# Expert weights of the last pair: the second half of w2 in one sweep of 1024 columns instead of two of 512

## The chip, the cores and the metric

The kernel runs on one core of one Trainium2 chip. The metric is the device time of one execution in microseconds (us). Five engines take part: TensorE (PE; its weight loads are PEld), VectorE (DVE), ScalarE (ACT), GpSimd (POOL) and SyncE (SP), which here issues the loads. Each runs its own instruction list and waits for the others on semaphores. The core's 16 DMA engines move the weights from HBM into SBUF.

## The reference

One transformer layer on 256 tokens of 2048 channels, all in fp32. The change lies in the last stage, the mixture of experts, its merge and the last layer norm:

```python
for e in range(N_EXPERTS):                                  # 16
    he = jax.nn.silu(xt @ w1[i, e]) * (xt @ w3[i, e])       # 2048 -> 1024
    moe = moe + combine[:, e:e + 1] * (he @ w2[i, e])       # 1024 -> 2048
ple = jax.nn.sigmoid(x @ w_ple_gate[i]) * (p[i] @ w_ple[i])
x = layer_norm(ALPHA * x + moe.reshape(B, S, D) + ple, ln2_g[i], ln2_b[i])
```

Each expert's w1, w3 and w2 are 8 MB, so the 16 experts need 400 MB of weights; a token uses two experts.

## The kernel before, in words

**Pairs of experts.** The experts are taken two at a time, in 8 pairs. For each expert up to 64 tokens are gathered into slots, so that a pair fills 128 partitions. A pair has 24 steps: 16 "up" steps (w1 and w3, L1198) and 8 "down" steps (w2). A step consumes one item of 2 MB (16 KB in each partition, two experts together for w2), and its last matmul raises `weights_used`. Items lie in a rotation of six buffers, so that the load of an item waits for the step six before it.

**The down step of the last pair.** For all pairs but the last a down item is 128 rows of both experts' w2 at the full width of 2048 columns. The last pair is different. Its items are listed in `LAST_W2` (L151): each entry is (first column, width, first block of 128 rows, number of blocks). Before the change the first four items are the columns 0 to 1023, two row blocks each; the next two are columns 1024 to 1535, four row blocks each; the last two are columns 1536 to 2047, four row blocks each. A contiguous piece of HBM is so 4 KB in the first four items and 2 KB in the last four. I call the items s0 to s7. The last one, s7, comes in two halves with semaphores of their own (`last_in`). An item is 8 matmuls of fp32, which the profile counts as 16.

**Panels.** The 2048 output columns are four panels of 512. Once a panel's w2 is through, five things follow. ACT scales it by the routing weight into `y_high` (L861). DVE makes the remainder `y_low` (L1781). PE spreads the slots back over the 256 tokens with a one-hot matrix, two products for each half of the tokens (`panel_done`, L1263 and L1264). DVE adds the result to the sum, takes the statistics for the layer norm and multiplies by the gain (L1850, L1852, L1856), for both halves of the tokens. The last panel is short: ACT copies it (L863), and PE spreads it in plain fp32 (L1266). After the last panel's sums come the variances, the root on ACT, a turn of the small columns on PE (L1276), the shifts (L1281), the last products (L1893 on DVE, L887 on ACT), and the stores.

**Order.** It is written out by hand, engine by engine. In PE's list `panel_done(0)` and `panel_done(1)` stand behind s4, `panel_done(2)` behind s6 and `panel_done(3)` behind s7. DVE's list takes the panels in turn: remainder, then for each token half add, statistics, gain. It makes the remainders of panels 0 and 1 first, that of panel 2 behind the six-operation groups of panels 0 and 1.

Of the kernel before, what the change touches and what calls it, by code (L numbers as in the profile page):

```python
# [27 lines left out]
PANEL = 512  # L28
# [23 lines left out]
UPS = 16  # L52
STEPS = UPS + W1C
# [94 lines left out]
    return 16 * sum(transfers(N_ITEMS + m) for m in range(STEPS) if ITEM_SLOT[N_ITEMS + m] == ITEM_SLOT[n])  # L148


LAST_W2 = [(0, 2 * PANEL, 2 * c, 2) for c in range(4)] + [(PANEL * j, PANEL, 4 * c, 4) for j in (2, 3) for c in range(2)]  # L151


def item_at(*item):
# [39 lines left out]
def build(nc, x, p, w_in, w_pa, w_pb, w_o, attn_sinks, relb_table, ln1_g, ln1_b, w_router, b_router,  # L194
          w1, w3, w2, w_ple, w_ple_gate, ln2_g, ln2_b, t5_table, square, bucket, out):
    with ExitStack() as ctx:
# [3 lines left out]
        def sem(name):  # L200
            return ctx.enter_context(nc.semaphore(name))
# [146 lines left out]
        weights_used = sem("weights_used")  # L348
# [78 lines left out]
        def wide(a):  # L427
            return a.rearrange("q a b -> q (a b)")
# [20 lines left out]
        def _(sp):  # L449
# [105 lines left out]
            def pair_loads(pair, i, steps=STEPS, between=0):  # L555

                for u in range(steps):
                    sp.wait_ge(weights_used, i * STEPS + ((GATED + 1 + between) * STEPS + u - RING_LOOP + 1))
                    load_step(N_ITEMS + u, pair, u)
# [14 lines left out]
            pair_loads(NPAIR - 1, n_rest, UPS)  # L574
            for c, (c0, width, k0, nk) in enumerate(LAST_W2):
                u = UPS + c
                sp.wait_ge(weights_used, n_rest * STEPS + ((GATED + 1) * STEPS + u - RING_LOOP + 1))
                parts = ((0, nk),) if c < len(LAST_W2) - 1 else ((0, nk // 2), (nk // 2, nk))
                for half, (a, b) in enumerate(parts):
# [38 lines left out]
        def _(act):  # L618
# [207 lines left out]
            def pair_steps(it, panel=None, last=False):  # L826
                if it is FIRST:
                    act.wait_ge(weights_used, 6)
                    x1_hi(range(8))
                    act.wait_ge(x1_ready, 2)  # L830
                    act.wait_ge(p_ps, 1)
                    act.copy(wide(PH), PS[:, 4, :]).then_inc(hi_ready, 1)
                    act.activation(spare[:, 2:3], epst[:, :], ACT.Silu)
                if last:
                    act.wait_ge(ln2_in, 16 * 6)
                    act.copy(ln2_rows, ln2_raw).then_inc(rows_hi, 1)
                    act.copy(every_row, every_row32).then_inc(rows_hi, 1)
                silu(it, 0)
                if last:
                    for j in range(NP_):  # L840
                        act.wait_ge(g_ps, j + 1)
                        act.copy(ln2_gain[:, PANEL * j:PANEL * (j + 1)], PS[:, B_Y4 + j, :]).then_inc(g_ready, 1)
                if panel is not None:
                    for n in range(GATE_UNITS):
                        gate_hi(panel, n)
                act.wait_ge(ht_ps, it(2, 1))
                act.copy(HT[:, 0:4, :].rearrange("q k s -> q (k s)"), PS[:, B_H1, :]).then_inc(ht_act, 1)
                if panel is not None:
                    act.wait_ge(units_used, U_MOE + GATE_UNITS * panel + 16)
                    if panel >= 1:  # L850
                        act.wait_ge(ple_added, panel)
                    act.activation(sig, PS[:, 4:6, :], ACT.Sigmoid, scale=1.0 / ALPHA).then_inc(sig_ready, 1)
                    act.activation(spare[:, 3 + panel:4 + panel], epst[:, :], ACT.Silu)
                silu(it, 1)
                if last:
                    ct_copy(it)
                    act.wait_ge(ct_ready, it(1, 1))
                    for j in range(NP_):
                        act.wait_ge(weights_used, it(STEPS, UPS + (4, 4, 6, 8)[j]))
                        if j < NP_ - 1:  # L860
                            act.activation(y_high(j), PS[:, B_Y4 + j, :], ACT.Identity, scale=wslot[:, 0:1]).then_inc(y_hi, 1)  # L861
                        else:
                            act.activation(Y[:, PANEL * j:PANEL * (j + 1)], PS[:, B_Y4 + j, :], ACT.Identity, scale=wslot[:, 0:1]).then_inc(y_last, 1)  # L863
                    return
                gathered_copy(it, 1, 0)
                ct_copy(it)
                act.wait_ge(weights_used, it(STEPS, STEPS))
                act.wait_ge(ct_ready, it(1, 1))
                for j in range(NP_):
                    act.activation(y_high(j), PS[:, B_Y4 + j, :], ACT.Identity, scale=wslot[:, 0:1]).then_inc(y_hi, 1)  # L870
# [21 lines left out]
        def _(pe):  # L892
# [59 lines left out]
            for n in range(4 * K_KVA, 4 * K_Q):  # L952
# [7 lines left out]
                for h in range(2):  # L960
                    k = 2 * n + h
                    for v in range(2):
                        c = UNIT // 2 * h + P * v
# [89 lines left out]
            for s in range(34):  # L1053
# [10 lines left out]
                if s < 32:  # L1064
                    j, c = s // 4, s % 4
# [185 lines left out]
            def last_w2(it):  # L1251

                def panel_done(j):
                    if j == 0:
                        pe.wait_ge(ct_ready, it(1, 1))
                    if j < NP_ - 1:
                        pe.wait_ge(y_lo, it(4, j + 1))
                    else:
                        pe.wait_ge(y_last, 1)
                    for t in range(TT):  # L1260
                        o, c = PS[:, (B_Y4 if t == 0 else 0) + j, :], CTR[:, P * t:P * t + P]
                        if j < NP_ - 1:
                            pe.matmul(o, c, y_high(j), start=True, stop=False)  # L1263
                            pe.matmul(o, c, y_low(j), start=False, stop=True).then_inc(sum_ps, 1)  # L1264
                        else:
                            pe.matmul(o, c.bitcast(F32), Y[:, PANEL * j:PANEL * (j + 1)], start=True, stop=True).then_inc(sum_ps, 1)  # L1266

                def gained_sum(j):

                    pe.wait_ge(gained, 2 * j + (2 if j < NP_ - 1 else 1))  # L1270
                    pe.matmul(PS[:, B_Y4 + j, :], ident[:, :], acc[:, 1, PANEL * j:PANEL * (j + 1)], start=True, stop=False,
                              skip_group_check=True)

                def turn_columns(t):
                    pe.wait_ge(cols_ready, t + 1)
                    pe.transpose(PS[0:LN2_ROWS, 3, P * t:P * t + P],  # L1276
                                 ln2_cols[:, t].rearrange("q b c -> q (b c)")[:, 0:LN2_ROWS].bitcast(F32), ident[:, :]).then_inc(cols_ps, 1)

                def shifted(t, j):
                    pe.wait_ge(turned_ready, t + 1)  # L1280
                    pe.matmul(PS[:, B_Y4 + j if t else j, :], ln2_turned[:, P * t:P * t + P], ln2_rows[:, PANEL * j:PANEL * (j + 1)],  # L1281
                              start=(t == 0), stop=True, skip_group_check=True).then_inc(shift_ps[t], 1)

                pe.wait_ge(g_ready, NP_)
                for s, (c0, width, k0, nk) in enumerate(LAST_W2):
                    if s < len(LAST_W2) - 1:
                        pair_arrived(it, None, UPS + s)
                    for q in range(nk):
                        if s == len(LAST_W2) - 1 and q % (nk // 2) == 0:
                            pe.wait_ge(last_in[q // (nk // 2)], 32)  # L1290
                        for j in range(width // PANEL):
                            for e in range(2):
                                w = item_kn(step_of(it, None, UPS + s), width, CW * e, CW)
                                mm = pe.matmul(PS[SLOTS * e:SLOTS * e + SLOTS, B_Y4 + c0 // PANEL + j, :],  # L1294
                                               hidden(k0 + q, e), w[:, q, PANEL * j:PANEL * j + PANEL],
                                               start=(k0 + q == 0), stop=(k0 + q == W1C - 1), skip_group_check=True)
                    mm.then_inc(weights_used, 1)
                    if s == 1:
                        spread_matrix(it, True)
                    if s == 4:  # L1300
                        panel_done(0)
                        panel_done(1)
                    if s == 6:
                        panel_done(2)
                panel_done(3)
                for j in range(3):
                    gained_sum(j)
                turn_columns(0)
                for j in range(3):
                    shifted(0, j)  # L1310
                gained_sum(3)
                turn_columns(1)
                for j in range(NP_):
                    shifted(1, j)
                shifted(0, 3)
# [600 lines left out]
```

## Time and profile before

| | |
|---|---|
| time, median of 3 runs | 1641.68 us (1641.51 to 1642.26) |
| time of the profiled execution | 1643.27 us |
| its span | 1641.5 us |
| PE, PEld busy | 94%, 55% |
| DVE, ACT, POOL busy | 37%, 29%, 4% |
| HBM read | 535.55 MB |
| mean granted clock of TensorE | 0.991 |

The span is the time from the first to the last recorded event; what lies around it is 1643.27 - 1641.5 = 1.8 us. PE is called busy for 94% of the span, but busy matmuls are pipelined and their ends modelled: from the page's 40 slices the DMA engines stand at nine tenths or more from slice 19 to slice 39, so that in the second half of the kernel the weights are what arrives last.

### The profile page before, as it was taken

The numbers are of one execution on the slowest core, as the hardware profiler recorded it, in microseconds if no ns is written. First come the engines' busy times: TensorE is split into PE (matmuls) and PEld (weight loads), VectorE is DVE, ScalarE is ACT, GpSimd is POOL, SyncE is SP. The second block draws the span as 40 slices with busy tenths as digits, with TensorE's granted clock in tenths as the row PEclk, the third lists the DMA queues.
The fourth block names the chain that finished last, engine by engine and source line by source line (L and its number), as shares of the span: only waits on it lengthen the run. The fifth ranks groups of instructions, "written<-read, shape, count | busy, mean of one in ns | idle before, by whom it ended". The sixth has DMA issues, their size and how long they took to land.

```text
span 1641.5 us, 18206 instructions
## 1 busy us (share of the span) xinstructions
PE 1549.3 (94%) x7418; PEld 897.8 (55%) x7418; DVE 603.1 (37%) x1133; ACT 469.1 (29%) x901; POOL 71.6 (4%) x78
## 2 busy tenths in 40 slices
PE   9999999999999999998999999899899879889877
PEld 7888877777788887343453453454444233233222
DVE  5555566666676665312222121211211201101105
ACT  4444455555555443111121120120120010011001
POOL 1100023322100000000000000000000000000000
PEclk9999999999999999999999999999999999999999
DMA  9855544454485746899999999999999999999996
GB/s 338 281 184 179 189 163 138 155 203 140 135 294 185 282 170 240 329 421 423 421 417 424 421 422 418 423 422 419 417 424 425 427 424 426 428 423 424 428 414 233
DMA packets 108555, 538.82 MB, mean 328 GB/s; under 512 B 7662, under 2 KB 10414, under 8 KB 77494
## 3 DMA queue, kind: packets, MB, share of 16 engines
q1 hardware_dynamic: 106892, 531.32, 82.0%
q0 software_dynamic: 1152, 4.24, 0.7%
q10 hardware_dynamic: 432, 2.16, 0.4%
q8 instruction: 55, 0.90, 0.2%
q14 instruction: 24, 0.20, 0.0%
HBM read 535.55 MB, written 2.15 MB: 328 GB/s over the span
## 4 chain that ended last, share of the span: by engine, by line
PE 75%; DMA 22%; DVE 1%; issue 1%; SPq 1%; ACT 0%; POOL 0%; ACTq 0%; DVEq 0%
PE PS L928 37%; PE PS L1198 16%; DMA ring<-in_w 14%; PE PS L1213 10%; DMA QKT<-in_w 8%; PE PS L1175 4%; PE PS L1020 1%; PE PS L1041 1%; PE PS L1031 1%; PE PS L965 1%; PE PS L1294 1%; SPq L581 1%; PE PS L950 0%; PE PS L940 0%; PE PS L1222 0%
## 5 line engine op out<-in xcount | busy, mean ns | idle before, releaser
L928 PE MATMUL PS<-W,XH 128*128 128x512 f32 x1536 | 482.2, 395 | 0.0
L1409 DVE TENSOR_TENSOR W<-ring,W 128x512 fp32r<-128x512 f32 x392 | 271.8, 700 | 191.4 <-ACT W L628 188.1
L928 PEld LDWEIGHTS PS<-W,XH 128*128 128x128 f32 x1536 | 284.8, 189 | 75.8 <-issue 16.1
L628 ACT CAST W<-ring 128x512 fp32r<-128x512 f32 x392 | 242.3, 621 | 229.0 <-PE PS L928 225.2
L928 PE MATMUL PS<-W,XL 128*128 128x512 f32 x768 | 300.3, 391 | 0.0
L1198 PE MATMUL PS<-ring,gates 128*64 128x512 f32 x1120 | 259.4, 609 | 34.3 <-DMA ring<-in_w 34.0
L1198 PEld LDWEIGHTS PS<-ring,gates 128*64 128x64 f32 x1120 | 77.9, 140 | 197.1 <-issue 144.7
L1198 PE MATMUL PS<-QKT,gates 128*64 128x512 f32 x704 | 160.7, 602 | 17.0 <-DMA QKT<-in_w 16.8
L928 PEld LDWEIGHTS PS<-W,XL 128*128 128x128 f32 x768 | 144.7, 188 | 30.9
L1213 PE MATMUL PS<-ring,gates 128*64 128x512 f32 x496 | 110.9, 594 | 5.4 <-issue 2.5
L1198 PEld LDWEIGHTS PS<-QKT,gates 128*64 128x64 f32 x704 | 48.4, 138 | 116.8 <-issue 88.9
L1778 DVE TENSOR_TENSOR gates<-PS,gates 128x512 f32<-128x512 f32 x16 | 11.1, 692 | 222.4 <-PE PS L1198 221.0
L928 PE MATMUL PS<-W,gates_too 128*128 128x512 f32 x384 | 88.9, 390 | 0.0
L1213 PE MATMUL PS<-QKT,gates 128*64 128x512 f32 x352 | 79.3, 595 | 4.3 <-DMA QKT<-in_w 2.7
L1781 DVE SCALAR_TENSOR_TENSOR PT_too<-PS,rden,gates_too 128x512 fp32r<-128x512 f32 x16 | 11.3, 747 | 193.7 <-ACT gates_too L870 175.6
L928 PEld LDWEIGHTS PS<-W,gates_too 128*128 128x128 f32 x384 | 71.6, 188 | 14.7
L612 POOL TENSOR_SCALAR S<-S,rden 128x128 f32<-128x128 f32 (+1 forms) x64 | 62.0, 979 | 312.3 <-DVE rden L1485 312.3
L1213 PEld LDWEIGHTS PS<-ring,gates 128*64 128x64 f32 x496 | 35.2, 137 | 72.0 <-issue 69.1
L1770 DVE TENSOR_TENSOR X<-PS,X 128x512 f32<-128x512 f32 x56 | 36.1, 686 | 77.7 <-PE PS L1245 77.7
L1175 PEld LDWEIGHTS PS<-gates,biasB 128*128 128x128 f32 x512 | 58.3, 192 | 11.5 <-issue 11.4
L1175 PE MATMUL PS<-gates,biasB 128*128 128x128 f32 x512 | 61.2, 278 | 0.0
L1714 DVE TENSOR_TENSOR W<-ring,W 128x512 fp32r<-128x512 f32 x36 | 23.8, 689 | 82.7 <-ACT W L797 82.7
(270 smaller groups left out, 1024.1 us busy)
## 6 DMA issues: line engine op xcount, KB each, us to landing
ring<-in_w SPq DMA_DIRECT2D x70, 2048.0 KB, 17.3
QKT<-in_w SPq DMA_DIRECT2D x44, 2048.0 KB, 17.1
ring<-in_w SPq DMA_DIRECT2D x70, 1024.0 KB, 14.2
ring<-in_w_in SPq DMA_DIRECT2D x66, 1024.0 KB, 5.3
QKT<-in_w SPq DMA_DIRECT2D x48, 1024.0 KB, 14.4
XH_too<-in_w SPq DMA_DIRECT2D x10, 2048.0 KB, 24.7
ring<-in_w_o SPq DMA_DIRECT2D x16, 1024.0 KB, 5.1
ring<-in_w_pa SPq DMA_DIRECT2D x8, 1024.0 KB, 5.4
```

What stands on the lines that cost most here:

```text
L581: sp.dma_start(item_kn(N_ITEMS + u, width, CW * e, CW)[:, a:b, :], rows(w2[0][NE - 2 + e], k0 + a, b - a, c0, width)).then_inc(experts_in[ ...
L612: last = pool.tensor_scalar(S[:, s % 2, sub, 0:kt * P], S[:, s % 2, sub, 0:kt * P], rden[:, s % 2, sub:sub + 1], None, ALU.mult)
L628: act.copy(WH[:, n % UBUF, :], slot(d)[:, UNIT * q:UNIT * q + UNIT]).then_inc(wh_ready, 1)
L928: mm = pe.matmul(ps[:, t, :], a, b, start=(first and q == 0 and i == 0), stop=(last and q == count - 1 and i == 2), skip_group_check=True)
L965: mm = pe.matmul(PS[:, 2 * P_KVA + v, 0:SEQ], a, b, start=(k == 0 and i == 0), stop=(k == KT - 1 and i == 2))
L1020: mm = pe.matmul(PS[:, B_LOGIT + sub, 0:keys], QKT[h, 8 * br + i, P * t:P * t + P], rhs, start=True, stop=True)
L1175: mm = pe.matmul(o[:, k, :], Z[:, t, P * k:P * k + P], OH[:, t, :, :].rearrange("q e s -> q (e s)"), start=(k % 4 == 0 and t == 0), stop=( ...
L1198: mm = pe.matmul(PS[SLOTS * f:SLOTS * f + SLOTS, (B_H1, B_H3)[m] + e, :], XG[:, 4 * q + i, SLOTS * e:SLOTS * e + SLOTS], w[:, i, PANEL * f ...
L1213: mm = pe.matmul(PS[SLOTS * e:SLOTS * e + SLOTS, B_Y4 + j, :], hidden(c, e), w[:, e, PANEL * j:PANEL * j + PANEL], start=(c == 0), stop=(c ...
L1409: dve.tensor_tensor(WL[:, n % UBUF, :], slot(d)[:, UNIT * q:UNIT * q + UNIT], WH[:, n % UBUF, :].bitcast(F32), ALU.subtract).then_inc(wl_r ...
L1714: dve.tensor_tensor(WL[:, u % UBUF, :], item_slot(k)[:, UNIT * (n % 8):UNIT * (n % 8) + UNIT], WH[:, u % UBUF, :].bitcast(F32), ALU.subtra ...
L1770: dve.tensor_tensor(a, PS[:, B_Y4 + j, :], a, ALU.add).then_inc(acc_written, 1)
```

## The change

The four items of the columns 1024 to 2047 are cut like those of the columns 0 to 1023: two row blocks of 1024 columns each. All of the last pair's w2 is then in pieces of 4 KB. Since panels 2 and 3 are now complete at the same time, after s7, `panel_done(2)` moves behind s7, and ACT waits for s7 before it scales panel 2.

```diff
-LAST_W2 = [(0, 2 * PANEL, 2 * c, 2) for c in range(4)] + [(PANEL * j, PANEL, 4 * c, 4) for j in (2, 3) for c in range(2)]
+LAST_W2 = [(2 * PANEL * h, 2 * PANEL, 2 * c, 2) for h in range(2) for c in range(4)]
@@
                     for j in range(NP_):
-                        act.wait_ge(weights_used, it(STEPS, UPS + (4, 4, 6, 8)[j]))
+                        act.wait_ge(weights_used, it(STEPS, UPS + (4, 4, 8, 8)[j]))
@@
                     if s == 4:
                         panel_done(0)
                         panel_done(1)
-                    if s == 6:
-                        panel_done(2)
+                panel_done(2)
                 panel_done(3)
```

On PE the place is the end of the program. L1294 is a down step of the last pair (ring and QKT are the buffers of s6 and s7), L1263 and L1264 are the four products of panel 2, L1266 those of panel 3. Before:

```order
L1294 MATMUL PS<-ring,gates 64x512 [waits experts_in2]
L1294 MATMUL PS<-ring,gates 64x512 x7
L1257 REGISTER_ALU
L1263 MATMUL PS<-gates_too 128x512 [waits y_lo]
L1264 MATMUL PS<-gates_too 128x512
L1263 MATMUL PS<-gates_too 128x512
L1264 MATMUL PS<-gates_too 128x512
L1294 MATMUL PS<-QKT,gates 64x512 [waits last_in0]
L1294 MATMUL PS<-QKT,gates 64x512 x3
L1294 MATMUL PS<-QKT,gates 64x512 [waits last_in1]
L1294 MATMUL PS<-QKT,gates 64x512 x3
L1266 MATMUL PS<-gates,gates_too 128x512 [waits y_last]
```

The same place in the changed kernel:

```order
L1294 MATMUL PS<-ring,gates 64x512 [waits experts_in2]
L1294 MATMUL PS<-ring,gates 64x512 x7
L1294 MATMUL PS<-QKT,gates 64x512 [waits last_in0]
L1294 MATMUL PS<-QKT,gates 64x512 x3
L1294 MATMUL PS<-QKT,gates 64x512 [waits last_in1]
L1294 MATMUL PS<-QKT,gates 64x512 x3
L1257 REGISTER_ALU
L1263 MATMUL PS<-gates_too 128x512 [waits y_lo]
L1264 MATMUL PS<-gates_too 128x512
L1263 MATMUL PS<-gates_too 128x512
L1264 MATMUL PS<-gates_too 128x512
L1266 MATMUL PS<-gates,gates_too 128x512 [waits y_last]
```

The four products of panel 2 have moved from between s6 and s7 to behind s7, directly ahead of those of panel 3. The number of matmuls is the same.

DVE's list is the same in both but for line numbers. In it, the remainder of panel 2 (L1781) and its six operations stand ahead of the sums of panel 3, which end with the first L1607:

```order
L1781 SCALAR_TENSOR_TENSOR gates_too<-PS,rden,gates_too 128x512 [waits y_hi]
L1849 REGISTER_ALU
L1850 TENSOR_TENSOR X<-PS,X 128x512 [waits sum_ps]
L1852 BN_STATS stats<-X 128x6 [waits acc_written]
L1856 TENSOR_TENSOR X<-X,XL_too 128x512 [waits g_ready]
L1849 REGISTER_ALU
L1850 TENSOR_TENSOR X<-PS,X 128x512 [waits sum_ps]
L1852 BN_STATS stats<-X 128x6 [waits acc_written]
L1856 TENSOR_TENSOR X<-X,XL_too 128x512 [waits g_ready]
L1849 REGISTER_ALU
L1850 TENSOR_TENSOR X<-PS,X 128x512 [waits sum_ps]
L1852 BN_STATS stats<-X 128x6 [waits acc_written]
```

So nothing has moved on DVE; what these rows wait for is now later. The loads on SP keep their number and their 1 MB (512 KB for the halves of s7).

## Rows read from the trace of the kernel before

**Rows 1.** The page's chain that ended last, by engine.

```profile
PE 75%; DMA 22%; DVE 1%; issue 1%; SPq 1%; ACT 0%; POOL 0%; ACTq 0%; DVEq 0%
```

**Rows 2.** Busy time by stretch; columns named in the first row, GB/s last.

```profile
core 0: us, PE busy (x) PEld busy (x) DVE busy (x) ACT busy (x) POOL busy (x), PEclk, DMA share, GB/s
1555.00:1576.00 21.00, 16.05 (x72) 5.00 (x74) 0.00 (x0) 1.18 (x2) 0.00 (x0) 1.00 1.00 427
1580.00:1596.00 16.00, 12.90 (x62) 4.62 (x64) 2.28 (x10) 0.68 (x3) 0.00 (x0) 1.00 1.03 410
1602.00:1616.00 14.00, 11.50 (x52) 4.00 (x48) 6.98 (x11) 1.94 (x3) 0.00 (x0) 1.00 1.05 387
1617.00:1621.00 4.00, 4.00 (x19) 1.43 (x16) 1.76 (x3) 0.00 (x0) 0.00 (x0) 1.00 0.67 255
```

**Rows 3.** Timeline of PE, items s1 to s7: start, length, work, wait before it.

```profile
1590.31 3.65 PE L1294 MATMUL PS<-QKT,gates 128*64 128x512 f32 x16 [0.47 <-DMA QKT<-in_w]
...
1595.43 3.65 PE L1294 MATMUL PS<-ring,gates 128*64 128x512 f32 x16 [0.75 <-DMA ring<-in_w]
1600.55 3.65 PE L1294 MATMUL PS<-QKT,gates 128*64 128x512 f32 x16 [1.47 <-DMA QKT<-in_w]
1605.97 3.65 PE L1294 MATMUL PS<-XH_too,gates 128*64 128x512 f32 x16 [1.77 <-DMA XH_too<-in_w]
1609.55 0.50 PE L1263 MATMUL PS<-gates_too 128*128 128x512 f32 x1
...
1611.62 3.65 PE L1294 MATMUL PS<-ring,gates 128*64 128x512 f32 x16
1616.76 3.65 PE L1294 MATMUL PS<-ring,gates 128*64 128x512 f32 x16 [1.49 <-DMA ring<-in_w]
1620.35 0.50 PE L1263 MATMUL PS<-gates_too 128*128 128x512 f32 x1
...
1621.47 3.65 PE L1294 MATMUL PS<-QKT,gates 128*64 128x512 f32 x16
```

**Rows 4.** The loads of s7 (L581), issued from 1608 us on.

```profile
L581 SPq DMA_DIRECT2D QKT<-in_w x3: 464/1313/2647, 1607.6 to 1610.8; - x3
...
DMA to landing us min/median/max: 11.1/11.5/11.7
```

**Rows 5.** Timeline of a full panel's steps, panels 0 and 1.

```profile
1604.25 1.26 ACT L861 ACTIVATE gates_too<-PS,rden 128x512 fp32r<-128x512 f32 x2 [8.84 <-PE PS L1294]
1604.97 1.41 DVE L1781 SCALAR_TENSOR_TENSOR PT_too<-PS,rden,gates_too 128x512 fp32r<-128x512 f32 x2 [18.08 <-ACT gates_too L861]
...
1610.33 0.69 DVE L1850 TENSOR_TENSOR X<-PS,X 128x512 f32<-128x512 f32 x1 [3.95 <-PE PS L1264]
...
1612.26 0.68 DVE L1850 TENSOR_TENSOR X<-PS,X 128x512 f32<-128x512 f32 x1
...
1614.18 0.68 DVE L1850 TENSOR_TENSOR X<-PS,X 128x512 f32<-128x512 f32 x1
...
1618.02 0.74 DVE L1781 SCALAR_TENSOR_TENSOR gates_too<-PS,rden,gates_too 128x512 fp32r<-128x512 f32 x1
...
1621.11 0.69 DVE L1850 TENSOR_TENSOR X<-PS,X 128x512 f32<-128x512 f32 x1 [2.35 <-PE PS L1264]
```

**Rows 6.** Timeline behind s7: the last panel and what ends the kernel.

```profile
1625.17 0.69 ACT L863 ACTIVATE gates<-PS,rden 128x512 f32<-128x512 f32 x1 [9.16 <-PE PS L1294]
...
1625.91 1.98 PE L1266 MATMUL PS<-gates,gates_too 128*128 128x512 f32 x4 [0.79 <-ACT gates L863]
...
1627.07 0.69 DVE L1850 TENSOR_TENSOR X<-PS,X 128x512 f32<-128x512 f32 x1 [2.03 <-PE PS L1266]
...
1627.73 2.74 PE L1271 MATMUL PS<-X,ident 128*128 128x512 f32 x6
...
1631.04 0.30 PE L1276 MATMUL PS<-ident,XL 128*66 128x128 f32 x1 [0.57 <-DVE XL L1862]
...
1633.97 1.43 PE L1281 MATMUL PS<-W,XL 66*128 66x512 f32 x5 [0.35 <-ACT XL L884]
```

**Rows 7.** Busy time by stretch behind the last matmul, columns as in rows 2.

```profile
1638.00:1639.00 1.00, 0.00 (x0) 0.00 (x0) 0.00 (x0) 0.00 (x0) 0.00 (x0) 1.00 1.02 406
1639.00:1640.00 1.00, 0.00 (x0) 0.00 (x0) 0.00 (x0) 0.00 (x0) 0.00 (x0) 0.58 1.02 410
```

## The prediction

> **What bounds the kernel now.** I read four views, from the coarse to the fine. The page's chain [rows 1] says 75% PE and 22% DMA, which says little of the last 60 us. The stretches [rows 2] come next. They show the transfers at 427 GB/s while w1 and w3 arrive, at 410 GB/s in the stretch of the 4 KB pieces of w2, and at 387 GB/s in that of the 2 KB pieces; in the last 4 us they fade to 255 GB/s, some of the 16 engines being done before others. The third view is PE's timeline of the last pair [rows 3]. Items s2, s3, s4 and s6 begin when their transfer lands. Starts lie 5.12 us apart for 4 KB pieces (1590.31, 1595.43, 1600.55). From s3 at 1600.55 to s6 at 1616.76 it is 16.21 us for three items of 2 KB pieces, 5.40 us each. Both agree with the rates: 2.097 MB / 410 GB/s = 5.11 us, / 387 GB/s = 5.42 us.
>
> Behind s6 the bound changes. Its matmuls start at 1616.76, panel 2's four products start at 1620.35, s7's matmuls at 1621.47 without a wait in front, and they end at 1621.47 + 3.65 = 1625.12, which I call T. When did s7's data land? The last of its loads was issued at 1610.8 and such loads land 11.1 to 11.7 us later [rows 4], so at 1621.9 to 1622.5. PE wants the second half of s7 at 1621.47 + 3.65/2 = 1623.3. So T is set by PE's work behind s6's landing, with the last landing about 1 us from being late.
>
> The fourth view is the timeline behind T [rows 6]: ACT 1625.17, PE 1625.91, the first sum of panel 3 on DVE at 1627.07 = T + 1.95, and from there a chain of DVE, ACT and PE to the end in which nothing waits for DMA until the stores.
>
> **Part 1: 4 KB instead of 2 KB pieces (s4 to s7).** Gain. s3 lands as before. With the pace of the 4 KB rows s6 starts at 1600.55 + 3 x 5.12 = 1615.91 instead of 1616.76: 0.85 us earlier. Bounds: nothing gained if the pace stays at 5.40; and if the pieces ran at w1's 427 GB/s (4.91 us an item), 16.21 - 14.73 = 1.48 us. I take 0.85, since the 410 GB/s row has the same width, matrix and buffers. The loads' waits for buffers don't change, and SP is ahead by 11 us or more [rows 4]. The eight products of panels 0 and 1 stand between s4 and s5 as before and take 1611.62 - 1609.55 = 2.07 us; s5 then starts at 1605.67 + 3.58 + 2.07 = 1611.3, 0.5 us behind its landing at 1610.79, and ends before s6 lands. That costs nothing.
>
> **Part 2: panel 2's products leave the place between s6 and s7.** 1621.47 - 1620.35 = 1.12 us less on PE ahead of T [rows 3]. s6 then takes 1620.35 - 1616.76 = 3.59 us and s7 3.65 us, so T' = 1615.91 + 3.59 + 3.65 = 1623.15. The other limit is the last landing: s6's plus one item, 1615.91 + 5.12 = 1621.03, plus half of s7's matmuls, 1.83: 1622.86. PE's own work still decides, by 0.3 us, and T' is 1625.12 - 1623.15 = 1.97 us earlier. From the landings of rows 4 less 4 x 0.28 = 1.1 us, the last half would land at 1620.8 to 1621.4, and T' would be at most 1623.2. The two ways agree. With no gain in pace the landing stays at 1622.2 (1616.76 + 5.40) and T' = 1624.0, both ways again.
>
> **Part 3: all of panel 2 now stands behind T.** Loss. This work used to lie in time in which PE and DVE waited for s7: DVE had been idle for 2.35 us when it began the first sum of panel 2 at 1621.11 [rows 5]. ACT, DVE and PE have to hand it on in turn:
> - ACT starts at T + 0.05 (1625.17 against 1625.12), and DVE's remainder starts 0.72 us after ACT (1604.25 to 1604.97): T + 0.77.
> - The remainder takes 0.74 us (1618.02) and PE starts 0.05 us after its releaser (1625.86 to 1625.91): T + 1.56.
> - From panel 0's first product (1609.55) to the first sum on DVE (1610.33) is 0.78 us: T + 2.34.
> - A token half takes 1.92 us on DVE (1612.26 to 1614.18: add, statistics, gain). Two of them: T + 6.18.
>
> Only then comes the first sum of panel 3, at T + 1.95 before. The tail behind T grows by 6.18 - 1.95 = 4.23 us. Bounds: DVE alone needs the six operations, 3.84 us, so that is the least even if ACT and PE cost nothing more than they did. For the most I take the handover of the last panel, where 1.21 us pass from ACT's end (1625.86) to DVE's sum (1627.07) instead of the 0.05 + 0.78 us used here: 4.6 us.
>
> What is queued behind the moved products: `panel_done(3)`. ACT's copy of panel 3 ends near T + 1.4, PE is through with panel 2's products at about T + 1.56 + 1.12 = T + 2.7, and the first sum of panel 3 could start 1.16 us later (1625.91 to 1627.07), at T + 3.8. DVE asks for it at T + 6.18, so this is covered by 2.3 us. The six passes of L1271 took 2.74 us and ended 0.57 us ahead of L1276 [rows 6]; the third pair now waits for panel 2's gain, just at T + 6.2, and is over at T + 7.1, against T + 10.1 for L1276. Covered too. Behind the first sum of panel 3 every step is the same.
>
> **The sum.** -0.85 (pace) - 1.12 (products out of the way) + 4.23 (panel 2 behind the end) = +2.26 us. For the profiled execution: 1643.27 + 2.26 = 1645.5 us, span 1643.8. It ran 1.6 us above the median of the runs shown, 1641.68, so that the forecast for the median is 1643.9 us: slower by 0.14%. A measurement of this kernel can tell about 0.2% from no change, which is 3.3 us. The forecast lies inside that.
>
> **Rivals.**
>
> A. The pace doesn't change with the piece. s6 lands at 1616.76, T' = 1616.76 + 3.59 + 3.65 = 1624.0, and only 1.12 us are gained: +3.1 us, 1644.8. Against it stands the step from 387 to 410 GB/s in rows 2, with the piece as what differs. For it: those rows lie 20 us apart, and the fade at the end [rows 2] need not shrink. The Trainium skill, "DMA: Bandwidth & Descriptors", section Specifications, sets the least transfer for line rate at 512 B; by that rule 2 KB pieces are at full rate already, and this rival is what it gives. The rows above do not agree with it here: 387 against 410 GB/s. Chance 12%.
>
> B. The end falls on the slower side, by over 0.2%: TensorE's clock falls in the longer tail. In the rows the clock is granted at 1.00 (2.4 GHz) until 1639 and at 0.58 in the next microsecond, a fall to the 1.2 GHz level [rows 7], after PE's last matmul at 1633.97 + 1.43 = 1635.4: some 3.7 us of idleness. The change makes PE idle from about T + 7.1 to T + 10.1, 3.0 us, where it was idle for 0.57 us. If the clock falls there, the PE work from L1276 at 1631.04 to the first shift of L1281 at 1633.97, at most 2.9 us, is on the path and may double: +2.3 + 2 to 2.9, 1646.0 to 1646.8. It decides only if the idle stretch reaches the 3.7 us seen. Against it: 3.0 is short of that. Chance 8%.
>
> C. The pace gains much more. If all eight items of 4 KB came at 4.91 us, which needs s0 to s3 to have been held back by the smaller pieces queued behind them, s6 would start 1600.55 - 3 x 0.21 + 3 x 4.91 = 1614.65, T' = 1621.9: +4.23 - 3.2 = +1.0, 1642.7. The rows speak against it: s1 to s3 were at 5.12 already with 4 KB pieces. Chance 6%.
>
> D. Panel 2 isn't on the path behind T (DVE takes panel 3 first, or its tail has slack): -1.97 us, 1639.7. DVE's order, which takes panel 2's six operations first, excludes the one, and the gapless DVE rows behind 1627.07 the other. Chance 4%.
>
> **How the numbers follow.** The forecast has 70%, A 12%, B 8%, C 6%, D 4%. The predicted time is that of the likeliest, 1643.9. Its own spread is 4.23 with 3.84 to 4.6 and the pace's gain with 0 to 1.48, so 1642.9 to 1645.1. The range for 8 in 10 takes in A and C: 1642.4 to 1645.3. Slower by over 0.2%, above 1645.0, hold B (8%), half of A, where a last landing at the late end of rows 4, 1622.5, makes T' 1624.3 and the sum +3.4 (6%), and the upper edge of the forecast's own spread (6%): 20%. Faster by over 0.2%, below 1638.4, would need D with some of C: 3%. The rest, 77%, lies within 0.2%.
>
> **What would show each step.** In the changed kernel's profile: the stretch of s4 to s6 at 408 to 412 GB/s, and the starts of s3 to s6 5.12 us apart, for part 1. s7's first matmul directly behind s6's last one, 3.6 us after s6's start, and T near 1623.2, for part 2. For part 3: DVE idle from its last work on panel 1 until about T + 0.8, then L1780, a wait of 0.8 us for PE, six operations in 3.85 us, and the first sum of panel 3 at T + 6.2. A granted clock of 1.00 until the last matmul rules out B. I would be wrong at the root if the first sum of panel 3 came before T + 5, or if the item starts stayed 5.40 us apart.

## The result, and the profile after

The changed kernel takes 1645.46 us in the median of 14 runs (1644.09 to 1646.31) against 1641.95 us for the kernel before in 14 runs beside it (1640.80 to 1644.03). The ratio of the two is 1.0018, with a 95% interval of 1.0011 to 1.0025: some 3.0 us slower. The forecast was +2.26 us on a median of 1641.68. On that median the ratio gives 1644.6 us, inside the range (1642.4 to 1645.3) and in its upper part. The two medians by themselves lie 3.5 us apart, and 1645.46 is just above the range. The profiled execution of the changed kernel took 1644.5 us, with a span of 1642.7 us.

The page of the changed kernel says as little as that of before about the last 60 us (the chain by engine, compare [rows 1]):

```profile
PE 75%; DMA 22%; DVE 1%; issue 1%; SPq 0%; ACT 0%; POOL 0%; DVEq 0%
```

The stretches say more. First the transfers, stretch by stretch, with the columns of [rows 2] (GB/s last):

```profile
1580.00:1596.00 16.00, 12.99 (x64) 4.61 (x62) 2.27 (x10) 0.68 (x3) 0.00 (x0) 1.00 1.03 410
1598.00:1612.00 14.00, 11.32 (x50) 4.32 (x52) 4.66 (x8) 1.27 (x2) 0.00 (x0) 1.00 1.03 410
...
1628.00:1630.00 2.00, 1.08 (x2) 0.25 (x2) 1.93 (x4) 0.29 (x1) 0.00 (x0) 1.00 0.00 0
1630.00:1632.00 2.00, 0.22 (x1) 0.11 (x1) 1.83 (x8) 0.29 (x1) 0.00 (x0) 1.00 0.00 0
1632.00:1634.00 2.00, 1.65 (x6) 0.98 (x6) 1.90 (x8) 0.26 (x1) 0.00 (x0) 1.00 0.00 0
1634.00:1636.00 2.00, 1.65 (x5) 0.89 (x4) 1.61 (x3) 0.51 (x2) 0.00 (x0) 0.50 0.11 43
```

Two things are to be seen. The pace of 410 GB/s no longer drops to 387 in the second stretch: the 4 KB pieces do what was expected of them. The pages count the pieces too, 2048 packets fewer for the same bytes (before, then changed); the 8.4 MB of s4 to s7 are 4096 pieces of 2 KB or 2048 of 4 KB:

```profile
DMA packets 108555, 538.82 MB, mean 328 GB/s; under 512 B 7662, under 2 KB 10414, under 8 KB 77494
DMA packets 106507, 538.82 MB, mean 328 GB/s; under 512 B 7662, under 2 KB 10414, under 8 KB 75446
```

And the granted clock, third from the end, reads 0.50 in the last stretch, while PE is at work there (1.65 of 2 us). Before, it was 1.00 (2.4 GHz) up to the last matmul, which ended at 1635.40:

```profile
1635.00:1636.00 1.00, 0.40 (x2) 0.00 (x0) 0.49 (x1) 1.00 (x3) 0.00 (x0) 1.00 0.93 381
```

Next the timeline of PE in the changed kernel, the rows that answer to [rows 3] and [rows 6]:

```profile
1599.22 3.65 PE L1294 MATMUL PS<-QKT,gates 128*64 128x512 f32 x16 [1.47 <-DMA QKT<-in_w]
1604.34 3.65 PE L1294 MATMUL PS<-XH_too,gates 128*64 128x512 f32 x16 [1.47 <-DMA XH_too<-in_w]
...
1614.54 3.65 PE L1294 MATMUL PS<-ring,gates 128*64 128x512 f32 x16 [0.93 <-DMA ring<-in_w]
1618.03 3.60 PE L1294 MATMUL PS<-QKT,gates 128*64 128x512 f32 x16
1623.20 0.50 PE L1263 MATMUL PS<-gates_too 128*128 128x512 f32 x1 [1.57 <-DVE gates_too L1780]
...
1625.95 3.13 PE L1271 MATMUL PS<-X,ident 128*128 128x512 f32 x6
1631.78 0.30 PE L1276 MATMUL PS<-ident,XL 128*66 128x128 f32 x1 [2.69 <-DVE XL L1861]
...
1634.92 2.50 PE L1281 MATMUL PS<-W,XL 66*128 66x512 f32 x5 [0.35 <-ACT XL L884]
```

s3 to s6 is 15.32 us (16.21 before), s7 follows s6 directly, and T, the end of s7, is 1618.03 + 3.60 = 1621.63. Then comes what was hidden before: PE waits 1.57 us for panel 2's remainder, and later 2.69 us for the small columns (0.57 before). The last five shifts take 2.50 us instead of the 1.43 us of [rows 6].

DVE and ACT in the same kernel show the handover in turn and the six operations ahead of panel 3 (the answer to [rows 5]):

```profile
1621.68 0.69 ACT L861 ACTIVATE gates_too<-PS,rden 128x512 fp32r<-128x512 f32 x1 [17.49 <-PE PS L1294]
...
1622.40 0.75 DVE L1780 SCALAR_TENSOR_TENSOR gates_too<-PS,rden,gates_too 128x512 fp32r<-128x512 f32 x1 [5.94 <-ACT gates_too L861]
1623.97 0.69 DVE L1849 TENSOR_TENSOR X<-PS,X 128x512 f32<-128x512 f32 x1 [0.82 <-PE PS L1264]
...
1625.90 0.68 DVE L1849 TENSOR_TENSOR X<-PS,X 128x512 f32<-128x512 f32 x1
...
1627.82 0.68 DVE L1849 TENSOR_TENSOR X<-PS,X 128x512 f32<-128x512 f32 x1
```

Panel 3's first sum is the row at 1627.82, T + 6.19.

**A common ruler.** The changed kernel reaches s3 1.33 us earlier than the kernel before (1599.22 against 1600.55), and already issues its loads of w_o 1.4 us earlier, at 499.32 us instead of 500.74. Both kernels are the same there. In the eight profiles of this study s3 starts between 1598.03 and 1600.55, and nothing ahead of it was changed in any of them. Most of the difference goes with the clock near 440 us: the mean granted clock from 436 to 448 us is 0.72 in the two executions that issue the first load of w_o last (500.74 and 500.26 us), 0.86 in five (499.18 to 499.36) and 1.00 in the one that issues it first (498.45, the mixed cut). I therefore split each execution from s3 on, all in us:

| kernel | s3 to s6 | s3 to T | T to panel 3's first sum | from there to the end | s3 to the end |
|---|---|---|---|---|---|
| before | 16.21 | 24.57 | 1.95 | 14.43 | 40.95 |
| changed | 15.32 | 22.41 | 6.19 | 14.88 | 43.48 |
| changed, again | 15.35 | 22.43 | 6.20 | 15.50 | 44.13 |
| changed, idle filled | 15.33 | 22.42 | 6.20 | 14.41 | 43.03 |
| move alone | 16.21 | 23.31 | 6.19 | 16.10 | 45.60 |
| move alone, idle filled | 16.24 | 23.34 | 6.19 | 14.41 | 43.94 |
| pieces alone | 15.35 | 23.71 | 1.95 | 14.39 | 40.05 |
| mixed cut | 15.64 | 24.01 | 1.95 | 14.41 | 40.37 |

Each number is a difference of two starts or ends in the timelines (the end is the span). The experiments below explain the last six rows.

### The profile page after: what moved, and what is told of

The parts are those of the page before. It is cut to its first block, busy times and chain, and to the rows that moved or that the text cites. A ratio compares the mean times of both kernels' runs of the same rounds, so it can differ in the third digit from the quotient of the medians.

```text
span 1642.7 us, 18205 instructions
## 1 busy us (share of the span) xinstructions
PE 1547.5 (94%) x7418; PEld 897.0 (55%) x7418; DVE 603.3 (37%) x1133; ACT 469.2 (29%) x901; POOL 71.7 (4%) x78
## 3 DMA queue, kind: packets, MB, share of 16 engines
q0 software_dynamic: 1152, 4.24, 0.7%
q10 hardware_dynamic: 432, 2.16, 0.4%
## 4 chain that ended last, share of the span: by engine, by line
PE 75%; DMA 22%; DVE 1%; issue 1%; SPq 0%; ACT 0%; POOL 0%; DVEq 0%
PE PS L928 37%; DMA ring<-in_w 19%; PE PS L1198 16%; PE PS L1213 11%; PE PS L1175 4%; DMA QKT<-in_w 2%; PE PS L1020 1%; PE PS L1041 1%; PE PS L1031 1%; PE PS L965 1%; PE PS L1294 1%; DMA ring<-in_w_in 1%; SPq L581 0%; PE PS L1222 0%; PE PS L940 0%
```

## The experiments

The times of one kernel scatter by 2 to 5 us between executions, so that the ratio of each experiment has an interval of about +-0.09%, 1.5 us. The splits above come from one profiled execution each; they are far finer for what repeats, and tell little of what varies.

**1. The changed kernel again.** No edit.

> The changed kernel once more, as the common measure for the three others. T is the end of the last w2 matmul, s3 the start of item s3. Theory 1 (pace, moved products, panel 2 behind the end, and a clock that falls in the longer idle stretch): T at s3 + 22.4, first sum of panel 3 at T + 6.2, TensorE's granted clock at 0.5 before the last shifts; 2.3 to 3.0 us slower than before. Rival 2 (the fall of the clock was one execution's accident): clock at 1.00 until the last matmul, and about 2.0 us slower.

Measured: ratio to before 1.0022 (1.0013 to 1.0032), median 1646.32 against 1642.33 us. T at s3 + 22.43, first sum at T + 6.20. The clock fell again, and earlier (stretches of this execution, clock third from the end):

```profile
1630.00:1632.00 2.00, 0.39 (x2) 0.20 (x2) 1.85 (x10) 0.56 (x2) 0.00 (x0) 1.00 0.00 0
1632.00:1633.00 1.00, 1.00 (x4) 0.78 (x5) 0.93 (x3) 0.00 (x0) 0.00 (x0) 0.92 0.00 0
1633.00:1634.00 1.00, 1.00 (x2) 0.18 (x1) 0.98 (x2) 0.00 (x0) 0.00 (x0) 0.50 0.00 0
```

```profile
1631.26 0.30 PE L1276 MATMUL PS<-ident,XL 128*66 128x128 f32 x1 [2.69 <-DVE XL L1861]
```

PE's L1276 started at 1631.26 here. A mean of 0.92 over the microsecond from 1632 on puts the fall at 1632.84, which is 1.6 us behind it; in the first profile it fell at 1634.0, 2.2 us behind. The whole tail was 15.50 us instead of 14.88. The fall was no accident of one execution, but its place shifts. The central ratio, +3.6 us, is above the 2.3 to 3.0 I had expected; the interval holds them.

**2. The idle stretch filled.**

```diff
                 for j in range(3):
                     gained_sum(j)
+                for n in (PANEL, PANEL, PANEL // 2):
+                    pe.matmul(PS[:, 0, 0:n], ident[:, :], ln2_gain[:, 0:n], start=True, stop=True)
                 turn_columns(0)
```

> The changed kernel with three idle fp32 matmuls (512, 512 and 256 columns, into a bank that nobody reads any more) in the stretch in which TensorE waits for VectorE behind the third gained sum. Theory 1: the clock stays at 1.00, the shifts of the second token half take 1.4 us instead of 2.5, and the kernel is 0.4 to 0.7 us faster than the changed one (part of the gain lies beside the stores). Rival 2 (clock unimportant, the stores set the end): the clock stays up but the distance from panel 3's first sum to the end of the span stays at 14.9 us.

Measured: 1.0013 (1.0004 to 1.0022), median 1644.30, which is 2.0 us below the 1646.32 of the changed kernel measured beside it. Eight of its ten executions (1645.87 us and above) are slower than all eleven of the kernel with the gap filled (1645.31 at most), so that the fill does make it faster, and by more than the 0.4 to 0.7 us that I had expected. The profiled executions, 1644.63 and 1643.27 us, are the second fastest and the fastest of their groups, so that their splits need not show the usual price. The timeline of this kernel:

```profile
1628.19 2.31 PE L1308 MATMUL PS<-XL_too,ident 128*128 128x512 f32 x6
1631.05 0.30 PE L1276 MATMUL PS<-ident,XL 128*66 128x128 f32 x1 [0.54 <-DVE XL L1863]
...
1633.98 1.43 PE L1281 MATMUL PS<-W,XL 66*128 66x512 f32 x5 [0.35 <-ACT XL L884]
```

The useless matmuls (L1308) stand in PE's gap, L1276 isn't late, and the shifts are back at 1.43 us. From panel 3's first sum to the end it is 14.41 us, the value of before, and not the 14.9 that the rival wanted. The sum from s3, 43.03 us, is 2.08 above before. So in these profiles the clock is the whole of the rest beyond T's gain and panel 2's loss.

**3. The move alone.** The changed kernel with the cuts of before.

```diff
-LAST_W2 = [(2 * PANEL * h, 2 * PANEL, 2 * c, 2) for h in range(2) for c in range(4)]
+LAST_W2 = [(0, 2 * PANEL, 2 * c, 2) for c in range(4)] + [(PANEL * j, PANEL, 4 * c, 4) for j in (2, 3) for c in range(2)]
```

> Only the move: the items keep the 2 KB pieces of before, but panel 2 is scaled, spread and summed behind s7. Theory 1: items 5.4 us apart; T bound by the landing of s7's second half, 1.1 us earlier than before (s3 + 23.5); first sum of panel 3 at T + 6.2; in all 0.85 us more than the changed kernel from s3 on, so 3.1 to 3.8 us slower than before. Rival 3 (the small pieces cost nothing in the end, since the engines' uneven finish decides): same time as the changed kernel within 0.3 us from s3 on.

Measured: 1.0025 (1.0016 to 1.0035), +4.1 us. s6 is back at s3 + 16.21, T at s3 + 23.31: 0.9 us later than with 4 KB pieces, not the same, so that the rival is out. It is 0.2 us earlier than I had put down: the landing of s7's second half, which was to decide, held nothing up, as s7's matmuls ran through in 3.62 us. The transfers are back at the slower pace in the same place of the program:

```profile
1598.00:1612.00 14.00, 11.34 (x50) 4.32 (x52) 4.67 (x8) 1.26 (x2) 0.00 (x0) 1.00 1.05 387
```

The first sum is again at T + 6.19. The rest, 16.10 us, is the longest of all. In this execution the clock fell at 1633.3, 0.9 us behind the start of L1276 (1632.36), and nearly all that follows ran at half clock (PE's timeline, then its stretches):

```profile
1632.36 0.30 PE L1276 MATMUL PS<-ident,XL 128*66 128x128 f32 x1 [2.69 <-DVE XL L1861]
1633.01 1.43 PE L1281 MATMUL PS<-W,XL 66*128 66x512 f32 x3 [0.35 <-ACT XL L884]
1634.23 1.91 PE L1271 MATMUL PS<-X,ident 128*128 128x512 f32 x2
1635.94 0.42 PE L1276 MATMUL PS<-ident,XL 128*66 128x128 f32 x1
1636.71 2.50 PE L1281 MATMUL PS<-W,XL 66*128 66x512 f32 x5 [0.35 <-ACT XL L884]
```

```profile
1632.00:1633.00 1.00, 0.30 (x1) 0.11 (x1) 0.97 (x6) 0.28 (x2) 0.00 (x0) 1.00 0.00 0
1633.00:1634.00 1.00, 0.99 (x3) 0.82 (x4) 0.93 (x5) 0.00 (x0) 0.00 (x0) 0.65 0.00 0
1634.00:1635.00 1.00, 1.00 (x3) 0.48 (x2) 0.96 (x3) 0.00 (x0) 0.00 (x0) 0.50 0.00 0
```

**4. The pieces alone.** Panel 2 closed at its old place; s6's and s7's products for panel 2 run into panel 3's bank.

```diff
-                        act.wait_ge(weights_used, it(STEPS, UPS + (4, 4, 8, 8)[j]))
+                        act.wait_ge(weights_used, it(STEPS, UPS + (4, 4, 6, 8)[j]))
...
-                                mm = pe.matmul(PS[SLOTS * e:SLOTS * e + SLOTS, B_Y4 + c0 // PANEL + j, :],
+                                b = 3 if s >= 6 else c0 // PANEL + j
+                                mm = pe.matmul(PS[SLOTS * e:SLOTS * e + SLOTS, B_Y4 + b, :],
...
-                panel_done(2)
+                    if s == 6:
+                        panel_done(2)
                 panel_done(3)
```

> Only the pieces: all items cut as in the changed kernel, but panel 2 is closed behind s6 as before. It leaves out panel 2's products with row blocks 4 to 7; their matmuls run into panel 3 instead, so that all work is there, at its old place. Theory 1: items 5.12 us apart, s6 0.85 us earlier, panel 2's four products again between s6 and s7, T at s3 + 23.7 against 24.57 before, first sum of panel 3 at T + 1.95, clock at 1.00: 0.8 us faster than before. Rival 3: no faster than before.

Measured: 0.9993 (0.9984 to 1.0002), -1.1 us by the centre, and not told from no change by the times. The split tells it: s6 0.86 us earlier, T at s3 + 23.71 as expected, the first sum at T + 1.95, and 40.05 us from s3 to the end, 0.90 less than before. The transfers run at the faster pace with nothing moved:

```profile
1598.00:1612.00 14.00, 11.58 (x52) 4.41 (x54) 4.92 (x8) 1.26 (x2) 0.00 (x0) 1.00 1.03 410
```

The pieces by themselves are worth what was put down for them. This is a price, not a kernel that could be used: panel 2 lacks half of its products.

**5. The move alone, idle filled.** Experiment 3 with the lines of experiment 2.

> The move with the 2 KB pieces and the three idle matmuls in TensorE's idle stretch. Theory 1 (the fall of the clock is a cost of the move, whatever the pieces): clock at 1.00 to the last matmul, distance from panel 3's first sum to the end of the span 14.4 us instead of 16.1, and so 1 to 2 us faster than the move without them; against before: -1.26 (T) + 4.24 = +3.0 us. Rival 2 (the clock costs at most 0.5 us, the rest of the 2 us between the two first kernels is scatter between executions): within 0.5 us of the move without them, +3.6 to +4.1 against before.

Measured: 1.0016 (1.0007 to 1.0025), median 1645.35, 1.3 us below experiment 3. The two were measured in different groups, whose kernel before had medians of 1642.51 and 1642.33 us. The last part is 14.41 us, and the sum from s3 is 2.99 us above before, as forecast. Rival 2 wanted +3.6 to +4.1; the time is at +2.6 with an interval from 1.1 to 4.1, which doesn't decide, but the split does: 16.10 became 14.41 us.

**6. A mixed cut.** It keeps panel 2's early end and leaves two items with 2 KB pieces instead of four.

```diff
-LAST_W2 = [(0, 2 * PANEL, 2 * c, 2) for c in range(4)] + [(PANEL * j, PANEL, 4 * c, 4) for j in (2, 3) for c in range(2)]
+LAST_W2 = [(0, 2 * PANEL, 2 * c, 2) for c in range(4)] + [(2 * PANEL, 2 * PANEL, 2 * c, 2) for c in range(2)] + [(PANEL * j, PANEL, 4, 4) for j in (2, 3)]
...
-                        act.wait_ge(weights_used, it(STEPS, UPS + (4, 4, 6, 8)[j]))
+                        act.wait_ge(weights_used, it(STEPS, UPS + (4, 4, 7, 8)[j]))
...
                     for q in range(nk):
+                        if s == 7 and q == 2:
+                            panel_done(2)
...
-                    if s == 6:
-                        panel_done(2)
```

> A version that keeps panel 2's early end and takes 4 KB pieces for two of the four items: s4 and s5 are columns 1024 to 2047 of row blocks 0 to 3, s6 is panel 2 and s7 panel 3 of row blocks 4 to 7, and panel 2's four products stand between the halves of s7. Theory 1 (only the pace and the place of panel 2 matter): s6 starts 15.65 us after s3 instead of 16.21 (two items at 5.12 and one at 5.40), T 8.36 us behind it, first sum of panel 3 at T + 1.95, clock at 1.00: 0.6 us faster than before. Rival (panel 2's handover through ScalarE and VectorE, now behind s6, comes too late for its place): a wait of up to 1 us ahead of L1263, or the first sum of panel 3 behind T + 2.3, and no gain.

Measured: 0.9994 (0.9985 to 1.0003), median 1641.13 against 1642.51. PE's timeline shows panel 2's products between the halves of s7, with no wait ahead of them:

```profile
1613.67 3.65 PE L1296 MATMUL PS<-ring,gates 128*64 128x512 f32 x16 [1.24 <-DMA ring<-in_w]
1617.15 1.89 PE L1296 MATMUL PS<-QKT,gates 128*64 128x512 f32 x8
1618.97 0.50 PE L1263 MATMUL PS<-gates_too 128*128 128x512 f32 x1
...
1620.10 1.94 PE L1296 MATMUL PS<-QKT,gates 128*64 128x512 f32 x8
1622.83 1.98 PE L1266 MATMUL PS<-gates,gates_too 128*128 128x512 f32 x4 [0.79 <-ACT gates L863]
```

From s3 to the end it is 40.37 us, 0.58 less than before. That is the forecast, and it is the only complete kernel here with a shorter tail than before. By the ratio's interval the times can't tell it from before.

## Why the prediction was right, and where it missed

**Pace (-0.85 us): right.** s3 to s6 took 15.32 us against a forecast of 15.36 and 16.21 before; experiments 3 and 4 take the pieces away and put them in alone, and the 0.9 us goes and comes with them. From 1598 to 1612 us the rate is 387 GB/s in all three kernels with 2 KB pieces there, 410 in all four with 4 KB, and 399 in the mixed cut. Rival A, no change of pace, is out. (The number of row blocks in an item changes together with the length of a piece; no run separates the two.) The Trainium skill, "DMA: Bandwidth & Descriptors", section Specifications, puts full rate at transfers of 512 B and more; measured here are 387 GB/s with 2 KB pieces and 410 GB/s with 4 KB pieces in the same place of the program, so that here the measurement decides against taking that line as "no gain above it". Rival C is out as well: the starts of s1 to s4 stay 5.12 us apart when all pieces behind them are 4 KB (s3 at 1599.22, s4 at 1604.34).

**Products out of the way (-1.12 us): right, and 0.15 low.** s7 starts 3.49 us behind s6, where I had taken the 3.59 us at which other work had followed, and s7 took 3.60 us for 3.65. With the pace, T came 2.16 us earlier relative to s3, for 1.97.

**Panel 2 behind the end (+4.23 us): right.** Step by step: DVE's remainder at T + 0.77 (forecast T + 0.77), PE at T + 1.57 (1.56), first sum of panel 2 at T + 2.34 (2.34), first sum of panel 3 at T + 6.19 (6.18). Panel 3's products were covered, as was L1271's third pair.

**The clock (0 in the sum, rival B at 8%): missed.** The step that failed is that the fall "decides only if the idle stretch reaches the 3.7 us seen", and that 3.0 us is short of that. In all three profiled executions with the stretch left open the clock fell to 0.5 (1.2 GHz) while there was work to do, and in none of the five whose stretch was about 0.6 us did it fall before the last matmul. It did not fall inside the stretch, where I looked for it. PE was idle from 1629.08 to 1631.78 in the changed kernel and the fall came at 1634.0, 2.2 us after PE had resumed; in the other two executions it came 1.6 and 0.9 us after the restart.

The 3.7 us of [rows 7] were no bound but one case of many. In the other four profiles without the open stretch the last matmul ends at 1635.41, 1637.61, 1632.94 and 1632.33, and by the rows below (experiments 2, 5, 4 and 6, clock third from the end) the clock falls 1.0, 0.9, 1.4 and 2.2 us later:

```profile
1636.00:1637.00 1.00, 0.00 (x0) 0.00 (x0) 0.27 (x1) 0.94 (x2) 0.00 (x0) 0.71 0.75 299
1638.00:1639.00 1.00, 0.00 (x0) 0.00 (x0) 0.47 (x1) 1.00 (x2) 0.00 (x0) 0.73 0.74 295
1634.00:1635.00 1.00, 0.00 (x0) 0.00 (x0) 0.00 (x0) 0.47 (x1) 0.00 (x0) 0.65 0.87 348
1634.00:1635.00 1.00, 0.00 (x0) 0.00 (x0) 0.00 (x0) 0.00 (x0) 0.00 (x0) 0.78 1.00 401
```

The trace of the kernel before held a warning too. Near 440 us PE waited 2.05 us for DVE (first row), and the clock fell at 437.7, 1.4 us into that wait and 0.7 us before its end (second row):

```profile
438.34 1.12 PE L1041 MATMUL PS<-PT,QKT 128*64 128x128 f32 x8 [2.05 <-DVE QKT L1491]
437.00:438.00 1.00, 0.00 (x0) 0.00 (x0) 1.00 (x3) 0.11 (x1) 0.00 (x0) 0.84 0.77 119
```

The same wait stands in all eight profiles. The clock fell in it or soon behind it in seven of them and stayed at 1.00 in the eighth, so that a wait of 2 us can cost the clock, and need not.

The rival also had the price in the wrong place. It doubled what PE does between L1276 and the last five shifts (2.9 us), and left out the shifts themselves. Measured, the fall came later and the shifts paid most: 1.07 us of the 1.28 us by which PE's last matmul lay further behind L1276 in the changed kernel (5.64 us against 4.36). Of these 1.28 us only 0.45 reached the end of the kernel. The three open executions paid 14.88 - 14.43 = 0.45, 15.50 - 14.43 = 1.07 and 16.10 - 14.43 = 1.67 us; the fall came 6.2, 5.5 and 4.9 us behind panel 3's first sum, so that the earlier the fall, the more it costs. That what PE loses is partly hidden beside DVE, ACT and the stores is how I read it; no run separates these.

**The sum.** -2.16 + 4.24 + 0.45 = +2.53 us for the first profile, and -2.14 + 4.25 + 1.07 = +3.18 us for the second, against +3.0 and +3.6 us by the ratios; both profiled executions were the second fastest of their groups. The forecast of +2.26 without the clock is close to the +2.1 us of the kernel with the gap filled. So the direction, and a size that can hardly be told from no change, came out by the three terms that were right. That the time still lies in the range is in part luck: the upper part of the range was there for a pace that doesn't change, which didn't occur, and the missing clock term of 0.5 to 2 us found room in it. With it the ratio's centre is +0.18% and its interval reaches past 0.2%, nearer to the slower side than I had it.

What stays open is what decides the place of the fall, and with it the mean price of the clock. The medians say 2.0 us (experiment 2) and 1.3 us (experiments 3 and 5), the profiles 0.5 to 1.7 us. The mean granted clock of the whole executions agrees with a fall in most of those with the stretch open: its median is 0.988 in experiment 1 against 0.990 in experiment 2, and 0.9885 in experiment 3 against 0.991 in experiment 5.

## What to carry to other kernels

A larger transfer piece must be set against what it delays: here 0.9 us of pace and 1.3 us of PE's time ahead of T were bought by moving 4.2 us of work from beside a transfer to behind the last one. Before a wider cut, count what is done under the last transfers now, and look for a cut that keeps the early finisher early, as the mixed one does. When a tail grows on VectorE or ScalarE, look at the matmuls behind the gap too: the clock can fall to half after TensorE has resumed. And before one idle stretch is taken as a bound for the clock, look for every fall in the trace and for what TensorE did ahead of it.

## What the runs showed of the hardware

- The granted clock fell after TensorE had resumed: 2.69 us without a matmul, then a fall 0.9 to 2.2 us after the restart, though PE was busy for 1.65 of the 2 us ahead of it in the changed kernel; it stayed at 0.50 to the end of the work. Three useless matmuls in the gap kept it at 1.00 in both kernels where they were put.
- Behind the last matmul of the kernel the clock stayed at 1.00 for anything from 0.9 to 3.8 us (five profiles). After one and the same wait of 2.05 us near 440 us it fell in seven profiles and not in the eighth.
- At 0.50 a group of five 66x512 products took 2.50 us instead of 1.43, a pair of fp32 passes for one panel 1.91 us instead of 1.02.
- The rate by contiguous piece in HBM, in one queue with 16 engines busy: 387 GB/s at 2 KB (three profiles), 410 GB/s at 4 KB (four).
- Executions of the same code differ by up to 2.5 us in when they reach the last items, a difference of which 2.3 us are already there near 500 us, with the clock's fall near 440 us. A comparison of tails needs a common point close to the change.
